# One tile ahead in the last expert part, and the attention's bias rows built during routing

### What does this kernel compute?

```python
def chunk_fn(hc):                                   # peer
    q = (hc @ w_query).reshape(PEER_CHUNK, PEER_HEADS, PEER_KEY_DIM)
    s1 = jnp.einsum('chk,nk->chn', q[..., :PEER_HALF_DIM], keys_1)
    s2 = jnp.einsum('chk,nk->chn', q[..., PEER_HALF_DIM:], keys_2)
    ...
    top_s, pos = lax.top_k(cand, PEER_TOPK)
    experts = jnp.take_along_axis(cand_idx, pos, axis=-1)
    gate = jax.nn.softmax(top_s.astype(jnp.float32), axis=-1).astype(hc.dtype)
    u = jnp.take(expert_u, experts, axis=0)
    act = jax.nn.gelu(jnp.einsum('chkd,cd->chk', u, hc))
    v = jnp.take(expert_v, experts, axis=0)
    return jnp.einsum('chk,chkd->cd', gate * act, v)
...
bias = table[t5_bucket(dist)].transpose(2, 0, 1).reshape(H, 2, Q_BLOCK, S)   # attention
s = jnp.where(dist >= 0, s + bias, -jnp.inf)
```

### What does the change do?

It has four edits.

- **One tile ahead.** A list `act_at` says which tiles are weighed, rounded and split in step i. Up to i = 58 it is tile i, at 59 it is tiles 59 and 60, and from 60 on it is tile i + 1.
- **Order and number of rows.** DVE does the first row of a step between `weigh` and `act_rest`, in both parts; in the last part also before the `down` slab's split as before. `rows_at` gives 3.2 rows per tile in the first part and 1.1 in the last.
- **Gate loads.** `load_g(n)` is issued behind the slab of tile 4n - 1 in place of tile 4n - 5.
- **Bias rows.** The table and buckets are loaded during routing. PE makes the four small matmuls after the ups of head 2, ACT writes the four pieces, and after each of the next 16 tiles of `up` (15 to 30) ACT issues one store of 320 KB: 8 maps x 16 copies x 640 values. The waits of the first feed-forward for the bias stores go. `table`, `buckets`, `sq` and `rstd_2` share one buffer `spare`.

```diff
+BIAS_HEAD = 2
+BIAS_PARTS = 8
...
+    b_out_done = 16 * 2 * BIAS_PARTS
...
+            if h == BIAS_HEAD:                        # PE, after the ups of the head; ACT likewise, with se.mul
+                pe.wait_ge(sm["table_in"], 32)
+                n = 0
+                for kind in range(2):
+                    for width, off in ((S, 0), (BIAS_L - S, S)):
+                        n += 1
+                        bank = claim(main, "bias", n - 1, sm["bias_row"], n)
+                        te.matmul(bank[0:DIL_HEADS, 0:width], table[:, kind * 8:kind * 8 + 8], buckets[:, kind, off:off + width],
+                                  start=True, stop=True).then_inc(sm["bias_mm"], 1)
...
+        def bias_rows(part):
+            kind, q = divmod(part, BIAS_PARTS)
+            some = slice(q * P // BIAS_PARTS, (q + 1) * P // BIAS_PARTS)
+            ac.wait_ge(sm["bias_row"], 4)
+            se.dma_start(b_dram[some, kind * 8:kind * 8 + 8, :].rearrange("q m x -> m q x"),
+                         by_dist[:, kind * BIAS_L:(kind + 1) * BIAS_L].unsqueeze(1).to_broadcast([DIL_HEADS, P // BIAS_PARTS, BIAS_L])).then_inc(
+                             sm["bias_out"], 16)
...
                 gelu_out(b)
                 b += 1
+                part = b - 1 - UP_PER_HEAD * (BIAS_HEAD + 1)
+                if 0 <= part < 2 * BIAS_PARTS:
+                    bias_rows(part)
...
+        def act_and_back(i):
+            act_half(i, gelu_slot(i))
+            after = i + GELU_SLOTS - 1
+            if after < EXPERT_TILES and tile_order[after] < KEPT_BACK:
+                gelu_back(after)
...
-            act_half(i, gelu_slot(i))
...
+            for n in act_at[i]:
+                act_and_back(n)
...
-            weigh(i)
+            for n in act_at[i]:
+                weigh(n)
             if b >= KEPT_BACK and b + 1 < EXPERT_TILES:
                 ahead(slab_of["up", b + 1])
-            act_rest(i)
-            for e in rows_at[i][:2]:
+            for e in rows_at[i][:1]:
+                row(e)
+            for n in act_at[i]:
+                act_rest(n)
+            for e in rows_at[i][1:2]:
                 row(e)
             ahead(slab_of["down", b])
...
-            if f == 0:
-                v.wait_ge(sm["bias_out"], b_out_done)
...
+            if i == raw_of[slab_of["query", 2 * BIAS_HEAD]]:
+                sp.wait_ge(sm["norm_sum"], 2)
+                nc.sync.dma_start(table, t["rel_bias"]).then_inc(sm["table_in"], 16)
+                nc.sync.dma_start(buckets, t["buckets"]).then_inc(sm["table_in"], 16)
...
-                if at % G_TILES == G_TILES - 1 and at // G_TILES + G_SLOTS - 1 < EXPERT_TILES // G_TILES and at >= G_TILES:
-                    load_g(at // G_TILES + G_SLOTS - 1)
+                if at % G_TILES == G_TILES - 1 and G_SLOTS <= at // G_TILES + 1 < EXPERT_TILES // G_TILES:
+                    load_g(at // G_TILES + 1)
...
-        due += 3.0 if tile_order[i] >= KEPT_BACK and i >= 1 else 1.2
+        due += 3.2 if tile_order[i] >= KEPT_BACK and i >= 1 else 1.1
...
+    first_kept = EXPERT_TILES - KEPT_BACK
+    act_at = [[i] if i < first_kept - 1 else [i, i + 1] if i == first_kept - 1 else [i + 1] if i + 1 < EXPERT_TILES else []
+              for i in range(EXPERT_TILES)]
```

More of the change, by code:

```diff
@@ L50 @@
 KEPT_BACK = 68
-BIAS_AT = 80
+BIAS_HEAD = 2
+BIAS_PARTS = 8
 BLOCKS_PER_GROUP = 2
@@ L151, in program @@
     tmp = sb("tmp", [P, 4, S])
-    sq = sb("sq", [P, 2, S])
+    spare = sb("spare", [P, 3 * S])
+    sq = spare[:, 0:2 * S].rearrange("p (a s) -> p a s", a=2)
+    rstd_2 = spare[:, 2 * S:3 * S]
+    buckets = spare[0:DH, 0:2 * BIAS_L].rearrange("p (a x) -> p a x", a=2)
+    table = spare[0:DH, 2 * BIAS_L:2 * BIAS_L + N_MAPS]
     rstd = sb("rstd", [P, S])
-    rstd_2 = sb("rstd_2", [P, S])
     sq_sum = sb("sq_sum", [P, S])
@@ L209, in program @@
     y_all = sb("y_all", [P, DT, D], stack=peer)
-    table = sb("table", [DH, N_MAPS], stack=peer)
-    buckets = sb("buckets", [DH, 2, BIAS_L], stack=peer)
     peer.close()
@@ L228, in program @@
     att.close()
+    by_dist = tmp[0:DIL_HEADS].rearrange("p a s -> p (a s)")
     lam_in = rstd_2[:, 0:4 * DH].rearrange("p (a d) -> p a d", a=4)
-    by_dist = tmp[0:DIL_HEADS].rearrange("p a s -> p (a s)")
     g_dram, b_dram = t["g_scratch"], t["bias_scratch"]
@@ L307, in done_down @@
         return sm["blocks"], end_of[slab_of[f"ffn_down{f}", 0] - 1] + FT * (n + 1)
-    b_out_done = 32
+    b_out_done = 16 * 2 * BIAS_PARTS
     chunks = DENSE // CHUNK
@@ L506, in tensor_program @@
                           w_hi[:, k % SPLIT_SLOTS, wide], w_lo[:, k % SPLIT_SLOTS, wide], i == 0, i == EXPERT_TILES - 1)
[L507 to L515, removed]
         turn = cycle(range(8))
@@ L810, in scalar_program @@
                 b += 1
+                part = b - 1 - UP_PER_HEAD * (BIAS_HEAD + 1)
+                if 0 <= part < 2 * BIAS_PARTS:
+                    bias_rows(part)
+            if h == BIAS_HEAD:
+                ac.wait_ge(sm["h_lo"], 2 * KT)
+                n = 0
+                for kind in range(2):
+                    for width, off in ((S, 0), (BIAS_L - S, S)):
+                        n += 1
+                        ac.wait_ge(sm["bias_mm"], n)
+                        se.mul(by_dist[:, kind * BIAS_L + off:kind * BIAS_L + off + width], banks_of["bias", n - 1][0:DIL_HEADS, 0:width],
+                               DH ** 0.5).then_inc(sm["bias_row"], 1)
         ahead(slab_of["up", b])
@@ L867, in scalar_program @@
                 ahead(slab_of["up", b + 1])
-            act_half(i, gelu_slot(i))
-            after = i + GELU_SLOTS - 1
-            if after < EXPERT_TILES and tile_order[after] < KEPT_BACK:
-                gelu_back(after)
+            for n in act_at[i]:
+                act_and_back(n)
             ahead(slab_of["down", b])
@@ L877, in scalar_program @@
                 se.activation(dots[:, h * TOPK:(h + 1) * TOPK], dots[:, h * TOPK:(h + 1) * TOPK], ACT.Gelu_apprx_tanh).then_inc(sm["dot_gelu"], 1)
[L878 to L890, removed]
         for tt in range(DT):
@@ L1683, in sync_program @@
                     load_g(n)
-                nc.sync.dma_start(table[:], t["rel_bias"]).then_inc(sm["table_in"], 16)
-                nc.sync.dma_start(buckets[:], t["buckets"]).then_inc(sm["table_in"], 16)
             if key == "down":
                 at = down_at[i]
-                if at % G_TILES == G_TILES - 1 and at // G_TILES + G_SLOTS - 1 < EXPERT_TILES // G_TILES and at >= G_TILES:
-                    load_g(at // G_TILES + G_SLOTS - 1)
+                if at % G_TILES == G_TILES - 1 and G_SLOTS <= at // G_TILES + 1 < EXPERT_TILES // G_TILES:
+                    load_g(at // G_TILES + 1)
             if key == "value" and stream[i - 1][1] != "value":
@@ L1762, in ffn_place_free @@
             lane.wait_ge(sm["x_peer"], KT)
-            lane.wait_ge(sm["bias_out"], b_out_done)
         else:
```

### What does the profiler show before the change?

One profiled execution on the slowest core, in us unless ns is written; L12 is line 12 of the kernel. 1 busy time (PEld: TensorE's weight loads), 2 busy tenths in 40 slices (PEclk: granted clock), 3 DMA queues, 4 the chain that ended last, 5 costly groups with the idle time before them and its releaser, 6 DMA issues.

```text
span 2856.3 us, 31768 instructions
## 1 busy us (share of the span) xinstructions
PE 2574.4 (90%) x12199; PEld 2163.9 (76%) x12199; DVE 1875.1 (66%) x3383; ACT 978.7 (34%) x1324; POOL 612.3 (21%) x418
## 2 busy tenths in 40 slices
PE   3997899999999999999942999799997987999997
PEld 2884689999998999998732777688885643788886
DVE  6797489979967888888722887544323647454433
ACT  2222233337753333333311334323223534333321
POOL 2400245550003444445310331100000001100000
PEclk9998999999999999999975999999998998999999
DMA  6542334456668999999966994232313210232221
GB/s 237 167 155 91 125 97 141 141 167 227 223 230 312 342 345 339 340 342 325 347 180 125 332 340 172 74 103 92 100 52 131 93 52 19 74 103 96 96 96 52
DMA packets 190262, 505.33 MB, mean 177 GB/s; under 512 B 16352, under 2 KB 83680, under 8 KB 188448
## 3 DMA queue, kind: packets, MB, share of 16 engines
q1 hardware_dynamic: 127296, 304.85, 31.4%
q0 software_dynamic: 38144, 138.43, 13.6%
q10 hardware_dynamic: 24672, 60.03, 6.9%
HBM read 457.37 MB, written 45.88 MB: 176 GB/s over the span
## 4 chain that ended last, share of the span: by engine, by line
PE 77%; DVE 11%; ACT 3%; ACTq 3%; issue 2%; DMA 2%; POOL 1%; another core or an unknown queue 1%; SPq 0%; DVEq 0%; POOLq 0%
PE bank L333 24%; PE bank L335 23%; PE bank L334 23%; PE bank L484 3%; DVE conv L1138 2%; DVE w_lo L1064 2%; ACTq L860 2%; ACT w_hi L671 1%; PE bank L590 1%; PE bank L614 1%; DVE ada_acc L1052 1%; POOL sq_sum L1566 1%; DVE y_tok L1356 1%; ACTq L888 1%
## 5 line engine op out<-in xcount | busy, mean ns | idle before, releaser
L333 PE MATMUL bank<-h_hi,w_hi 128*128 128x512 f32 (+1 forms) x2336 | 877.9, 376 | 41.1 <-DVE h_lo L1106 14.8
L334 PE MATMUL bank<-h_lo,w_hi 128*128 128x512 f32 (+1 forms) x2336 | 860.4, 368 | 0.0
L335 PE MATMUL bank<-h_hi,w_lo 128*128 128x512 f32 (+1 forms) x2336 | 860.2, 368 | 0.0
L1064 DVE TENSOR_TENSOR w_lo<-raw,w_hi 128x1024 fp32r<-128x1024 f32 x423 | 524.7, 1243 | 505.2 <-ACT w_hi L671 503.3
L671 ACT CAST w_hi<-raw 128x1024 fp32r<-128x1024 f32 x480 | 502.2, 1048 | 663.5 <-PE bank L335 562.9
L333 PEld LDWEIGHTS bank<-h_hi,w_hi 128*128 128x128 f32 x2336 | 443.6, 190 | 103.4 <-issue 27.5
L334 PEld LDWEIGHTS bank<-h_lo,w_hi 128*128 128x128 f32 x2336 | 443.4, 190 | 54.9 <-issue 2.0
L335 PEld LDWEIGHTS bank<-h_hi,w_lo 128*128 128x128 f32 x2336 | 442.6, 189 | 53.4
L333 PE MATMUL bank<-w_hi,act_hi 128*128 128x512 f32 x768 | 307.8, 401 | 112.5 <-DVE act_lo L1334 110.9
L335 PE MATMUL bank<-w_hi,act_lo 128*128 128x512 f32 x768 | 304.8, 397 | 0.0
L334 PE MATMUL bank<-w_lo,act_hi 128*128 128x512 f32 x768 | 304.8, 397 | 0.0
(11 more groups left out here) (221 smaller groups left out, 2773.0 us busy)
## 6 DMA issues: line engine op xcount, KB each, us to landing
raw<-expert_u_dram SPq DMA_DIRECT2D x128, 512.0 KB, 4.7
raw<-expert_v_dram SPq DMA_DIRECT2D x128, 512.0 KB, 8.3
raw<-ffn_gate_up_dram SPq DMA_DIRECT2D x88, 512.0 KB, 3.3
raw<-w_in_dram SPq DMA_DIRECT2D x52, 512.0 KB, 4.3
raw<-ada_w_dram SPq DMA_DIRECT2D x48, 512.0 KB, 4.2
g_scratch<-stage ACTq DMA_DIRECT2D x12, 2048.0 KB, 7.2
g_tile<-g_scratch SPq DMA_DIRECT2D x32, 768.0 KB, 10.0
raw<-ffn_down_dram SPq DMA_DIRECT2D x44, 512.0 KB, 3.3
```

Of the source, the lines that this page charges most:

```text
L333: te.matmul(out, a_hi, b_hi, start=start, stop=False)
L334: te.matmul(out, a_hi, b_lo, start=False, stop=False)
L335: te.matmul(out, a_lo, b_hi, start=False, stop=stop).then_inc(sm["blocks"], 1)
L1064: ve.tensor_tensor(w_lo[:, k % SPLIT_SLOTS, :], raw[:, i % RAW_SLOTS, :], w_hi[:, k % SPLIT_SLOTS, :].bitcast(F32), ALU.subtract).then_inc ...
```

### How fast was the old version?

| | |
|---|---|
| median of 3 runs | 2857.61 us (2855.99 to 2860.29) |
| profiled execution, own time | 2858.12 us |
| its span | 2856.3 us |
| PE busy | 2574.4 us, 90% |
| DVE busy | 1875.1 us, 66% |
| ACT busy | 978.7 us, 34% |
| POOL busy | 612.3 us, 21% |
| mean granted clock of PE | 0.959 |

### What was predicted before the run?

PE was taken to bound routing and the first expert part, DVE and a bias-store hole the last. Span 2856.3 - 98.5 - 26.1 + 2 + 3 + 12.4 = 2749.1 us, so a forecast of 2750 us, range 2733 to 2776.

### What happened to the run time?

Run time went down by 3.5%.

| | before | after |
|---|---|---|
| median of the runs | 2858.95 us (4 runs) | 2759.01 us (4 runs, 2755.43 to 2764.2) |
| ratio | | 0.9652, 95% interval 0.9636 to 0.9668 |
| span of the profiled execution | 2856.3 us | 2753.5 us |

The forecast was 2750 us. The profiled execution of the changed kernel is the fastest of its four, 3.6 us under their median. First the slices of its profile page: the hole is gone.

What follows compares the result with a forecast made beforehand.

Steps and rivals of the forecast that it cites:

- The hole: Last expert part, tiles 80 to 85: bias stores hold ACT's queue; moving them gives back 98.5 us.
- The row ahead of `act_lo`: First expert part: the inserted row makes PE start `down` late, 0.21 us per tile, 12.4 us in all.
- rival A: First expert part: the row before `act_lo` costs nothing, giving 2738 us; chance 0.12.
- The waits that were to show it: First expert part: PE was to wait for `act_lo` in most tiles, by 0.1 to 0.2 us.
- One tile ahead: Last expert part: making `act_lo` a tile early cuts 67 periods from 4.51 to 4.12 us, gaining 26.1 us.
- the bounds of this edit: Last expert part: making `act_lo` a tile early was to gain between 13 and 28 us.
- Rival B: Last expert part becomes bound by transfers, 2752 to 2763 us, say 2760; chance 0.12.
- The bias stores in routing: Routing: ACT's issues and the 105 us of transfers were taken as hidden, at no cost; bias matmuls cost 3 us.
- the upper bound of 6 for routing: Routing: the cost of the bias work moved there was forecast as 3 us, with bounds 2.5 and 6.
- the signs that the prediction named for being wrong: ACT's issues in routing lasting several us, PE waiting in routing, or DVE waiting for transfers in the last part.
- Rival C: Routing: packets of the bias parts block their engines for other work, costing 31 us, 2781 us; chance 0.10.
- Rival D: Routing: ACT waits for each of 16 bias parts, 10.4 us each, 166 in all, 2916 us; chance 0.04.

Runs made afterwards that it cites:

- run 4: The kernel before with only the bias edit, 16 stores of 320 KB in routing; median 2771.93 us, ratio 0.9699.
- Run 7: The kernel before with its bias stores still at tile 80, as two 2560 KB stores from 128 partitions; median 2770.22 us, ratio 0.9689 to the kernel before.
- run 1: The changed kernel with DVE making `act_lo` ahead of the first row again in the first part; median 2742.98 us, ratio 0.9596 to the kernel before.
- run 6: The changed kernel with 8 bias stores of 640 KB, one behind every third tile of `up`; median 2746.23 us, ratio 0.9604 to the kernel before.
- run 3: The changed kernel with SP issuing the 16 bias stores, each behind an `up` slab load; median 2749.69 us, ratio 0.9618 to the kernel before.
- run 8: The kernel before with all edits except the bias one, bias stores still at tile 80; median 2845.03 us, ratio 0.9953.
- run 5: The changed kernel with four bias stores of 1280 KB from 128 partitions behind tiles 15 to 18; median 2745.8 us, ratio 0.9606 to the kernel before.
- run 9: The changed kernel with four bias stores from 128 partitions and `act_lo` ahead of the first row; median 2731.49 us, ratio 0.9558 to the kernel before.

### Why was the prediction right, and where its sizes were off?

The time, 2759 us, lies inside the range and 9 us over the forecast. That it came so near is partly luck: in the account of the span, routing lost 10.9 us more than forecast and the last part gained 7.0 us more. By its steps:

- **The hole.** 98.5 us, right: run 4, which has this edit alone, gives 98.7. Its mechanism, too: stores at 50 GB/s on half of the engines hold ACT. Run 7 shows that their shape set that rate; whether it was the eight source partitions, the outermost dimension or the row order in DRAM that made each packet slow is open.
- **The row ahead of `act_lo`.** 12.4 us forecast, 12.9 measured, by the mechanism named (run 1), so rival A fell. The forecast start of `down`, 0.14 us behind the end of `act_lo`, came out as 0.15. The waits that were to show it are not in the list of waits: they show only in the distance of starts.
- **One tile ahead.** 26.1 us less 2 of waits were forecast. 129.6 - 98.5 = 31.1 were measured: 67 x (4.51 - 4.08) = 28.8, no waits, and some 2 us at the changeover. 4.12 us was taken from the first part, where `down` alternates with `up`; alone it takes 4.08. One sum behind the bounds of this edit was off: 1.2 rows' bytes in 4.51 us are 343 GB/s and not 346, which would have put the lower bound of its gain at 10 us and not 13.
- **Rival B**, transfers as the bound, fell: 386 GB/s over 50 us and 369 over 200 us, and PE waits for none. The Trainium skill's 358 GB/s per core (DMA: Bandwidth & Descriptors, Specifications) is not a bound here: 369 GB/s over 200 us are above it.
- **The bias stores in routing.** This is the term that was mis-sized: the prediction costed ACT's issues at nothing, at most 0.52 us each, and the queue's 32.8 us of work per head as hidden. They cost 11.5 us, and the upper bound of 6 for routing didn't hold. Two of the signs that the prediction named for being wrong came: ACT's issues last several us, and PE waits in routing. The earlier trace rows had the sign of it, the second store's 18.33 us. The prediction read that as a matter of 5.24 MB queued at once; run 6 shows that it is a matter of issuing faster than the stores finish. Five stores are issued within some 23 us of a head, each 6.55 us long at 50 GB/s, and from the third on ACT stands. Rival C had the right stage (2781 us) but another mechanism, packets in the way of other queues; run 3 has the same packets and loses 2.7 us.
- **Rival D**, slower, was right that an issue holds its engine, for 4 us and not 10, and for 11 of the 16 parts.
- **Not forecast:** 1.5 us less ahead of tile 0. From the gelu of tile 39 to `act_lo` of tile 0 it is 223.5 us before, and 223.3 and 224.4 in runs 7 and 8, where the table and bucket loads are still among the first slab loads there; it is 222.0, 220.4, 220.5 and 221.8 in the changed kernel and in runs 4, 5 and 9, where they are not. That these loads are the cause was not tried by itself. And 2.5 us more behind the experts. Why the latter is there was not tried; the granted clock in the first 100 us behind the experts is 0.91 against 0.93.

### What carries over to other kernels?

Before a slow transfer is moved or cut up, look at its rate and its share: 50 GB/s at a share of 0.47 said that half of the engines worked and worked slowly, and reshaping the store to 128 source partitions took away nearly nine tenths of the damage in place. If a slow transfer must stay, don't issue it from an engine on the path to PE more often than it finishes: spaced out, most issues of a 640 KB store took 0.4 to 1.3 us; in a row, from the third on, issues of a 320 KB store took 3.8 to 4.6 us each. And when an instruction is slipped in ahead of one that PE waits for, count the margin in that very tile: 1.15 us of slack didn't cover a row of 1.14, because of the 0.14 us from DVE's end to PE's start.

### What did the runs show that I had not expected?

The engine that issues narrow stores one behind the other is held from the second or third on, on ACT (0.58, 1.19, then 4.23 us) and on SP (0.34, 2.50, then 4.50 us) alike. Stores of the same bytes from 128 partitions, in another row order, are issued in at most 1.2 us each, and their packets take 0.10 us in place of 0.38. One core alone moves 369 GB/s for 200 us and 386 over 50 us. A delay of PE of 0.2 us per tile, 57 times over, shows in no list of waits and adds up to 12.9 us.
